# Row sums of the attention exponentials: ScalarE's accumulator replaced by TensorE products with a column of ones

## The diff under test

The exponentials no longer write a sum. A column of ones is set once. For each head and each half of the keys, TensorE multiplies the masked, transposed exponentials by it, into 8 columns of the bank that the attention output's transpose uses later in the pass. The wait for that bank therefore stands ahead of these products now. VectorE adds the sink's exponential (column 128) to the sums, and then takes the reciprocal as before.

```diff
+    one_b = bf("one_b", 16)[:, 0:1]
...
+    def row_sums(n):
+
+        return ps[4 + tp_at["att_mix", n] % 2][:, 256:264]
...
             e.wait_ge(*at("att", n - 1) if n > 0 else at("u_out", NA - 1))
+            if n == 0:
+                e.wait_ge(*at("memo", "one"))
+            sums = row_sums(n)
+            tp_bank(("att_mix", n))
             for h in range(8):
                 for kk in range(2):
+                    e.matmul(sums[:, h:h + 1], ptb[:, 8 * kk + h, :], one_b, start=(kk == 0), stop=(kk == 1))
                     ins = e.matmul(ps[7][:, h * 64:(h + 1) * 64], ptb[:, 8 * kk + h, :],
                                    Vt[:, n + kk, (h // 4) * 64:(h // 4 + 1) * 64], start=(kk == 0), stop=(kk == 1))
             ins.then_inc(*up("pv", n))
 
         def turn_att(n):
             e.wait_ge(*at("att", n))
-            o = tp_bank(("att_mix", n))
+            o = psb[4 + tp_at["att_mix", n] % 2]
...
             if n >= 2:
                 e.wait_ge(*at("pT", n - 2))
+                e.wait_ge(*at("den", n - 2))
             for h in range(8):
-                e.activation(pbf[n % 2][:, h, 0:129], ps[h // 2][:, h % 2 * 256:h % 2 * 256 + 129], AF.Exp, bias=negm[:, h:h + 1],
-                             accum_out=rsum[n % 2][:, h:h + 1]).then_inc(*up("expo", (n, h)))
+                e.activation(pbf[n % 2][:, h, 0:129], ps[h // 2][:, h % 2 * 256:h % 2 * 256 + 129], AF.Exp, bias=negm[:, h:h + 1]).then_inc(*up("expo", (n, h)))
...
         def denominators(n):
             e.wait_ge(*at("expo", (n, 7)))
+            e.wait_ge(*at("pv", n))
+            e.tensor_tensor(rsum[n % 2], row_sums(n), pbf[n % 2][:, :, 128], ALU.add).then_inc(*up("den", n))
+            e.wait_ge(*at("den", n))
             e.reciprocal(rden[n % 2], rsum[n % 2]).then_inc(*up("rden", n))
```

More of the change, by code:

```diff
@@ L56 @@
 prep_v prep_a lb_b lb_a lb_x lb_tp lb pw_keep
-score sel sinkc neg expo rden pT pt0 pt1 pv att att_sq att_tp att_mix
+score sel sinkc neg expo den rden pT pt0 pt1 pv att att_sq att_tp att_mix
 acol ars ars_inv
@@ L65 @@
 PH_A = ("bias_q w_vec w_pool sq ln rstd hn hn_tp hnT u_acc u_out z_tp z_act z_vec z_edge acc rope_a rope_b rope_add v_out v_tiles "
-        "prep_v prep_a lb_b lb_a lb_x lb_tp lb pw_keep score sel sinkc neg expo rden pT pt0 pt1 pv att att_sq "
+        "prep_v prep_a lb_b lb_a lb_x lb_tp lb pw_keep score sel sinkc neg expo den rden pT pt0 pt1 pv att att_sq "
         "att_tp att_mix").split()
@@ L1078, in dve @@
         e.memset(epst, EPS).then_inc(*up("memo", "epst"))
+        e.memset(one_b, 1.0).then_inc(*up("memo", "one"))
         e.wait_ge(*end("consts"))
```

## The program it belongs to

```python
s = einsum('bnqhgd,bnkhd->bnhgqk', qb, kk) * HEAD_DIM ** -0.5   # blocks of 128 queries, 256 keys
s = where(mask, s, MASK_VALUE)                                  # a band of 128 keys for each query
m = maximum(max(s, axis=-1), sink)                              # one learned sink for each of 8 heads
p = exp(s - m)
denom = sum(p, axis=-1) + exp(sink - m)
o = einsum('bnhgqk,bnkhd->bnqhgd', p / denom, vv)
```

## Baseline

| what | value |
|---|---|
| median of 3 runs | 1156.08 us |
| lowest and highest run | 1152.61 and 1195.94 us |
| span of the profiled execution (slowest core) | 1150.2 us |
| PE busy | 913.4 us (79%) |
| DVE busy | 796.1 us (69%) |
| ACT busy | 610.0 us (53%) |
| POOL busy | 425.2 us (37%) |
| first and last start of the exponentials | 212.5 and 360.3 us |

### Its profile

The page is one execution under the profiler, slowest core; times in us unless marked ns, Lnnn a source line. Parts: engine busy times, 40 slices in busy tenths (PEclk is TensorE's granted clock), DMA queues, the critical chain, the costliest instruction groups (busy, mean ns, idle before and its releaser), DMA issues.

```text
span 1150.2 us, 19210 instructions; the slowest of 8 cores (1140.1 to 1150.2 us)
## 1 busy us (share of the span) xinstructions
PE 913.4 (79%) x5568; PEld 479.8 (42%) x5568; DVE 796.1 (69%) x1296; ACT 610.0 (53%) x1228; POOL 425.2 (37%) x357
## 2 busy tenths in 40 slices
PE   2599998577776333443797789999999999999997
PEld 1265443244443212231233345555555555544443
DVE  3477767588886869985458878888888888532222
ACT  3674440388885666754544446666666666411111
POOL 1714463366620814552220005565555555200000
PEclk9899999699998556665899989999999999999999
DMA  8942372366690223339306643323323333133332
GB/s 246 301 149 93 129 174 65 74 166 166 172 212 4 51 25 74 74 102 216 123 1 209 210 167 112 110 111 111 110 111 111 110 115 120 61 125 113 110 115 88
DMA packets 52454, 141.89 MB, mean 123 GB/s; under 512 B 14760, under 2 KB 19368, under 8 KB 49136
## 3 DMA queue, kind: packets, MB, share of 16 engines
q1 hardware_dynamic: 45856, 127.81, 34.7%
q0 software_dynamic: 6496, 12.85, 6.6%
HBM read 128.50 MB, written 20.99 MB: 130 GB/s over the span
## 4 chain that ended last, share of the span: by engine, by line
PE 66%; DVE 14%; issue 8%; DMA 6%; SPq 3%; ACT 2%; DVEq 1%; POOL 0%; ACTq 0%; POOLq 0%
PE psum L809 27%; PE psum L835 13%; PE psum L557 6%; PE psum L590 4%; PE psum L768 3%; PE psum L778 2%; DMA xt<-xw 2%; DVE ptb L1287 2%; PE psum L735 2%; PE psum L745 1%; PE psum L565 1%; DMA rst<-ropes 1%; DVE xr L1448 1%; DMA gs<-Zp 1%; SPq L1640 1%
## 5 line engine op out<-in xcount | busy, mean ns | idle before, releaser
L809 PE MATMUL psum<-hn2T,wub 128*128 128x412 bf16 (+1 forms) x1760 | 309.5, 339 | 1.3 <-ACT hn2T L1036 1.3
L809 PEld LDWEIGHTS psum<-hn2T,wub 128*128 128x128 bf16 x1760 | 172.5, 98 | 137.6 <-issue 4.7
L1477 DVE SCALAR_TENSOR_TENSOR accv<-psum,cw_s,accv 128x410 f32<-128x410 f32 (+1 forms) x220 | 140.8, 640 | 54.0 <-ACT accv L1054 54.0
L1591 POOL TENSOR_TENSOR actT<-accg,accv 128x410 bf16<-128x410 f32 (+1 forms) x110 | 116.4, 1058 | 123.6 <-ACT accg L1059 112.9
L835 PE MATMUL psum<-wdb,actT 128*128 128x512 bf16 x704 | 152.1, 379 | 0.0
L557 PE MATMUL psum<-winu,hnT 128*128 128x512 bf16 x512 | 128.4, 397 | 19.6 <-ACT hnT L871 14.3
L1477 DVE SCALAR_TENSOR_TENSOR accg<-psum,cw_s,accg 128x410 f32<-128x410 f32 (+1 forms) x220 | 139.7, 635 | 4.3 <-ACT accg L1054 4.3
L1054 ACT ACTIVATE accv<-psum,cb_s,cw_s 128x410 f32<-128x410 f32 (+1 forms) x110 | 76.5, 695 | 78.5 <-PE psum L809 71.5
L835 PEld LDWEIGHTS psum<-wdb,actT 128*128 128x128 bf16 x704 | 68.9, 98 | 82.9
L1054 ACT ACTIVATE accg<-psum,cb_s,cw_s 128x410 f32<-128x410 f32 (+1 forms) x110 | 76.5, 695 | 28.2 <-PE psum L809 27.6
L590 PE MATMUL psum<-hnT,winq 128*128 128x512 bf16 (+2 forms) x440 | 85.7, 350 | 4.6 <-DVE tA L1127 4.6
(11 more groups left out here) (240 smaller groups left out, 1505.5 us busy)
## 6 DMA issues: line engine op xcount, KB each, us to landing
xt<-xw SPq DMA_DIRECT2D x64, 512.0 KB, 5.8
wus<-wup SPq DMA_DIRECT2D x22, 1024.0 KB, 5.8
wds<-wdown SPq DMA_DIRECT2D x22, 512.0 KB, 3.4
hnT<-xc POOLq DMA_DIRECT2D x40, 256.0 KB, 5.2
xr<-xo SPq DMA_DIRECT2D x16, 512.0 KB, 4.3
hs<-xr SPq DMA_DIRECT2D x16, 512.0 KB, 2.7
hr<-hs SPq DMA_DIRECT2D x16, 512.0 KB, 4.2
out<-ob SPq DMA_DIRECT2D x16, 512.0 KB, 2.9
```

Of the source, the lines that this page charges most:

```text
L809: ins = e.matmul(ps[(2 * k + gv) % 8][:, 0:n + 2], wgt[:, dc, gv * 128:(gv + 1) * 128], hn2T[:, dc, t0:t0 + n + 2], start=(dc == 0), stop= ...
L1477: e.scalar_tensor_tensor(a, ps[(2 * k + gv) % 8][:, 1 - i:n + 1 - i], cw3[:, ch, 1 - i:2 - i], a, ALU.mult, ALU.add).then_inc(*up("tap", ( ...
L1591: e.tensor_tensor(actT[:, fc, t0:t0 + n], accg[k % 3][:, 0:n], accv[k % 3][:, 0:n], ALU.mult).then_inc(*up("act_out", k))
```

## Forecast, written ahead of the run

The prediction took VectorE and its handovers to pace the attention loop. It summed 18 us for twelve passes and 3 us for five, less 1 us, to 20 us; with the median before and a spread allowance, 1176 us, range 1166 to 1187.

## Measured

Change in run time: +3.5%.

The changed kernel took 1193.66 us (median of 4 runs, 1192.52 to 1197.27) against 1155.9 us for the kernel before, measured beside it. The ratio is 1.0348, with a 95% interval of 1.0327 to 1.0368: 3.5% slower. Ratios here leave disturbed executions out, so a median now and then lies above what its ratio says.

What follows compares the result with a forecast made beforehand.

Steps and rivals of the forecast that it cites:

- taking out the accumulator reads: ScalarE, attention loop: 29.2 us of busy time removed, overlapping the exponentials; alone about 1 us gained at the loop's ends.
- an estimate of 2.1: ScalarE, attention loop: eight exponentials without their reads take about 2.1 us, where with reads they took 2.77 us.
- the products start 3.3 us after the first exponential: TensorE, attention loop: products by V wait for the weight block's eviction, starting near 293.45 instead of 291.81.
- VectorE's scaling of the attention output starts 1.5 us later: After products, addition, handover and reciprocal, scaling starts near 295.45 instead of 293.96; transpose, next scores and maxima follow.
- a pass with a weight block grows by 1.5 us: Attention loop: the 1.5 us delay counted in each of twelve passes carrying a weight block, 18 us.
- 5.27 was forecast: Scaling's start in a pass, from the first exponential at 290.18 to the forecast start near 295.45.
- VectorE and the handovers around it set the pace: Attention loop: the 8.95 us pass is paced there, since ScalarE waits for the maxima in every pass.
- 0.6 us for each of the five passes without a weight block: Other five passes: only products, addition and handovers, partly hidden by the second projection of u; 3 us in all.
- the forecast sum: Whole kernel: 18 us plus 3 us less 1 us, 20 us slower.
- The forecast's way to the other side: ScalarE paces the loop: 17 passes each lose 0.7 us, 12 us, 1144 us; chance within 2% 0.59, over 2% faster 0.01.

## Afterwards

### Why the prediction was wrong

The main cause: the wait for a PSUM bank that the change moved ahead of the products leaves TensorE idle for 1.5 us, only 0.6 us after a first idle stretch of 1.7 to 1.9 us, in each of the 12 loop passes in which ScalarE evicts a block of transposed weights from that bank. Behind it TensorE's granted clock falls from 1.00 to 0.50 in nearly every such pass of the slowest core (mean 0.78 between 240 and 340 us, against 1.00 before), and the projection of u and the work for the next scores run at the low clock. The kernel before with this wait moved, and nothing else of the change, was 3.8% slower; the changed kernel is 3.5% slower. The changed kernel with six useless products laid into that wait in each of the 12 passes was 1.2% faster than without them.

- Forecast: taking out the accumulator reads, 29.2 us of ScalarE's busy time, buys almost nothing, because they overlap their exponentials and nothing in a pass waits for these. Right. Eight exponentials up to the eviction behind them take 2.01 us (from 307.25 to 309.26) instead of 2.77, against an estimate of 2.1, and the loop got longer all the same.
- Forecast: the products start 3.3 us after the first exponential, behind the weight block's eviction, as the sums' bank was last that block's. Right: 3.23 us (from 307.25 to 310.48), and that wait is the only new one of size on TensorE (16.9 us in 12 passes).
- Forecast: VectorE's scaling of the attention output starts 1.5 us later, and a pass with a weight block grows by 1.5 us, 18 us in all. This is the step that failed. The pass grew by 3.3 us (from 8.95 to 12.2). Each of its terms was read from rows at full clock and the sum took it that the clock would stay there. With the clock held at 1.00 by useless products in the wait, the scaling starts 5.09 us after the first exponential (from 332.70 to 337.79) where 5.27 was forecast, and the pass takes 10.2 us, 1.25 us more than before. Core 4 of the changed kernel shows the same without useless products, in passes in which its clock stayed at 1.00: 5.09 us (from 334.47 to 339.56) and 10.2 us a pass. So the wait and its size were forecast well, and the clock was left out. The fallen clock makes the other 2 us of the pass: 2.7 to 3.4 us for a projection of u that took 1.74, 0.63 for the output's transpose instead of 0.38, 1.04 for the scores instead of 0.65, all ahead of the next maxima. The forecast had VectorE and the handovers around it set the pace; but in the chain of waits of the kernel before, between 280 and 300 us, TensorE's own work is 43% and VectorE's 34%, and a projection of u stands in it in every pass: what slows TensorE lengthens the pass.
- Forecast: 0.6 us for each of the five passes without a weight block. The same step failed: they grew by 2.1 us (from 7.8 to 9.9). With the clock held they take 8.3 us, 0.5 more than before. No weight block is waited for here, so the moved wait doesn't explain this part: with the wait alone moved these passes took 7.8 to 9.6 us, with the one-column products alone 8.1 to 10.1. Useless products in these passes too won back another 0.5% (1.0173 against 1.022), some 5 us.
- Together: with the clock held in nearly all passes (0.97 to 1.00 between 240 and 340 us, 1.00 from 340 to 380, on the eight cores) the changed kernel is 1.73% slower than the kernel before, 20 us of 1155.9, as much as the forecast sum. That it agrees to the microsecond is in part luck: 1.25 us in 12 passes and 0.5 us in five make 17.5 us, and 2.5 us come from a place that the forecast didn't have: on the slowest core one instruction of VectorE for the bias of u takes 1.8 us instead of 0.6, and its pass and the next take 11.7 and 11.2 us instead of 10.2. The rest of the loss, 1.0348 / 1.0173 = 1.7%, another 20 us, is the fallen clock. The useless products may cost a little themselves (0.8% in the kernel before, where they meet no second wait), so the clock's share is, if anything, larger.
- The forecast's way to the other side, a loop paced by ScalarE that would get 0.7 us shorter in each pass, did not show. Between the first and the last exponential ScalarE was idle for 80 us (busy 107.6 of 187.4) where before it was idle for 29 (busy 118.9 of 147.8). The 48.9 us of idle time in the row of the exponentials, from which the forecast read what sets the pace, are no measure of it: 40.4 of them are one wait ahead of the loop.

The Trainium skill's page "TensorE: Matmul & The Clock Gate", section "Part 1: The HAM clock gate (the "warmup" mystery)", says that a gate sets TensorE's clock at one of two levels by how busy the engine has been lately. This case's trace agrees: 0.50 and 1.00, on the slowest core with 0.50 following two idle stretches of 1.94 and 1.49 us. The same page's section "A second HAM failure mode: psum-queue depth-cycling" tells of frequent short idle times between groups of products that make the clock swing. The moved wait fits this: the clock swings between 0.50 and 1.00 in nearly every pass of the slowest core, with a mean of 0.78 between 240 and 340 us.

What stays open: the moved wait makes the fall far more likely, but it isn't enough by itself in a given pass. On core 4 of the changed kernel idle stretches of 1.72 and 1.50 us, with the same 0.61 us of work between them, left the clock at 1.00 from 300 to 340 us, and in the three other executions the highest mean clock is on core 3, core 2 or core 0. With the 16 one-column products alone, and no new wait, the kernel was 1.1% slower, and on its slowest core the clock still fell in about half of the passes. Why these cores and passes and not the others, no run tells. Nor does a run give the cost of VectorE's addition alone.

### What to carry to other kernels

Where TensorE waits, a wait of a microsecond or two can cost twice: once by its length, and again if the granted clock falls behind it. So read the PE clock and the idle stretches ahead of it before summing terms, and ask what a moved wait does to a loop that already has one idle stretch in each pass. When a small result is put into a shared bank, it takes over that bank's history: look up who used it last and when that use is evicted. Evicting the weight block ahead of the exponentials, a remedy that adds no work, won back more than half of the loss, but no variant tried here came down to the kernel before. And when the time is that of the slowest of several cores, look at more than one core before calling a pattern of idle stretches the reason for a fallen clock: another core may run the same pattern at full clock.

### What the runs showed of the hardware that was not expected

- The clock fell after two idle stretches of 1.94 and 1.49 us with 0.61 us of work between them, while the kernel before kept 1.00 with one of 1.72 us and, 2.8 us of work later, one of 0.74. With the wait alone moved the mean clock of the loop was 0.77 to 0.80 on all eight cores. In the changed kernel it was 0.77 to 0.93, and core 4 ran several passes with stretches of 1.72 and 1.50 us at 1.00.
- Work that feeds nothing can pay: six products of 128x512 in each of 12 waits made the changed kernel 1.2% faster, the same in every pass 1.7% (1.0173 / 1.0348 = 0.983).
- Sixteen one-column products in a pass, interleaved with 16 others, were enough to drop the mean clock of the loop from 1.00 to 0.91 on the slowest core (0.88 to 0.98 on the others), without any new wait.
- Without their accumulator reads, exponentials of 128x129 follow one another every 0.25 us (eight of them and the start of the next instruction in 2.01 us) instead of every 0.35 (2.77 us), though a read by itself is booked at 0.215 us.
